# Gathering the experts' tokens with plain fp32 products, one pair of experts at a time

### What is the reference?

```python
def expert_choice_ffn(x, w_router, w_gate_up, w_down):
    cap = EC_CAPACITY_FACTOR * T // N_EXPERTS            # 64
    aff = jax.nn.softmax(jnp.einsum('btd,de->bte', x, w_router), axis=-1)
    gate, idx = lax.top_k(jnp.swapaxes(aff, 1, 2), cap)
    xs = x[bidx, idx]                                    # the gather
    h = jnp.einsum('becd,edf->becf', xs, w_gate_up)      # 1024 -> 2048
    hg, hu = jnp.split(h, 2, axis=-1)
    ye = jnp.einsum('becf,efd->becd', jax.nn.silu(hg) * hu, w_down)
    ye = ye * gate[..., None]
    return jnp.zeros_like(x).at[bidx, idx].add(ye)       # the scatter

x = layer_norm(DN_ALPHA * x + mix, ln1_g, ln1_b)
x = layer_norm(DN_ALPHA * x + expert_choice_ffn(x, ...), ln2_g, ln2_b)
```

### Which lines change?

The gather multiplies X itself, in plain fp32, for one pair of experts (128 slots) at a time; X2H, X2L, the wait for them and the low halves of RTOK are gone. The expert outputs are accumulated in ACC, a tile of its own in the place of X2H, so that X stays whole: the residual is made from X in place by POOL (eight instructions, after the last gather), and DVE adds it to ACC at the start of G7. Where X2L was there are two more ring slots (`RS` = 15), and the two early chunks that lay in X now lie in ACC and are loaded with slots 5 to 7, 13 and 14, one stage of waits earlier. The one-hot matrix, the columns and the token copies are made per pair, which doubles their number and halves their width. LN1R and the second XS buffer move.

```diff
-RS = 13
-EARLY = 2
+RS = 15
-IN_X = (22, 26)
+IN_ACC = (22, 26)
...
+    gathers = {("G", 0, 2): (0, 2, 3), ("G", 0, 6): (0, 4, 5), ("G", 0, 10): (0, 6, 7), ("G", 0, 14): (1, 0, 1, 2, 3),
+               ("G", 1, 2): (1, 4, 5), ("G", 1, 6): (1, 6, 7)}
+    columns_at = {("G", 0, 10): 0, ("G", 1, 10): 1}
+    for g in range(2, LAST, 2):
+        gathers.update({("D", g - 1, 6): (g, 0, 1), ("G", g, 2): (g, 2, 3), ("G", g, 4): (g, 4, 5), ("G", g, 6): (g, 6, 7),
+                        ("G", g, 10): (g + 1, 0, 1, 2), ("G", g, 12): (g + 1, 3, 4, 5), ("G", g, 14): (g + 1, 6, 7)})
+        columns_at.update({("G", g, 8): g, ("G", g + 1, 6): g + 1})
...
-        for r in (5, 6, 7):
+        for r in (5, 6, 7, 13, 14):
             load(ringed[r])
+        for n in IN_ACC:
+            load(n)
...
-        for n in (*ringed[RS - 2:RS], 15, 34, 38, AFTER_LOGITS):
-            load(n)
-        sp.wait_ge(s["x2l"], TT)
-        sp.wait_ge(s["xt_ps"], KT)
-        for n in IN_X:
+        for n in (*ringed[11:13], 15, 34, 38, AFTER_LOGITS):
             load(n)
...
-        pool.wait_ge(gth, KT * QUADS)
-        for t in range(TT):
-            link(nc.gpsimd.tensor_tensor(RES[:, t, :], X2H[:, t, :].bitcast(F32), X2L[:, t, :].bitcast(F32),
-                                         ALU.add))
-        pool.wait_ge(spread1, 2)
-        for t in range(TT):
-            link(nc.gpsimd.tensor_tensor(RES[:, t, :], RES[:, t, :], LN1R[:, 0, :], ALU.mult))
+        pool.wait_ge(gth, KT * E // 2)
         pool.wait_ge(spread1, 4)
         for t in range(TT):
-            nc.gpsimd.tensor_tensor(RES[:, t, :], RES[:, t, :], LN1R[:, 1, :], ALU.add).then_inc(resid, 1)
+            link(nc.gpsimd.tensor_tensor(X[:, t, :], X[:, t, :], LN1R[:, 0, :], ALU.mult))
+            nc.gpsimd.tensor_tensor(X[:, t, :], X[:, t, :], LN1R[:, 1, :], ALU.add).then_inc(resid, 1)
...
+                slot_columns(x)
+                if x < LAST:
+                    dve.wait_ge(gth, KT * (x + 1))
+                    one_hot_tokens(x + 1)
+                else:
+                    dve.wait_ge(acc, 8 * (LAST - 1))
+                    for t in range(TT):
+                        dve.wait_ge(resid, t + 1)
+                        V.tensor_tensor(ACC[:, t, :], ACC[:, t, :], X[:, t, :], ALU.add).then_inc(whole, 1)
                 gated(x)
...
         for _ in range(29):
-            T.matmul(LIN[0][:, :], X2H[:, 0, 0:P], X2H[:, 0, 0:S], start=True, stop=True)
+            T.matmul(LIN[0][:, 0:P], X[:, 0, 0:P], X[:, 0, 0:P], start=True, stop=True)
...
-        pe.wait_ge(s["x2l"], TT)
-
-        def gather(p, d):
+        def gather(g, d):
...
-            if d >= 2:
-                pe.wait_ge(xsc, KT * p + d - 1)
-            o = SB[d % 2][:, 0:QE * CAP]
+            if KT * g + d >= 2:
+                pe.wait_ge(xsc, KT * g + d - 1)
+            o = SB[d % 2][:, 0:2 * CAP]
             for t in range(TT):
...
-                T.matmul(o, X2H[:, t, d * P:d * P + P], OHT[:, t, :], start=t == 0, stop=False)
-                ins = T.matmul(o, X2L[:, t, d * P:d * P + P], OHT[:, t, :], start=False, stop=t == TT - 1)
+                ins = T.matmul(o, X[:, t, d * P:d * P + P], OHT[:, t, :], start=t == 0, stop=t == TT - 1)
             ins.then_inc(gth, 1)
 
-        def columns(p, scattered):
-
-            if scattered:
+        def columns(g, scattered):
+
+            if g % 2:
+                pe.wait_ge(hc, 2 * g)
+            elif scattered:
                 pe.wait_ge(acc, scattered)
-            for j in range(2):
-                for t in range(TT):
-                    ins = T.matmul(TR[1][:, 34 * j:34 * j + 34], OHT[:, t, P * j:P * j + P], RTOK[:, t, :],
-                                   start=t == 0, stop=t == TT - 1)
+            for t in range(TT):
+                ins = T.matmul(TR[1][:, 0:1 + E], OHT[:, t, :], RTOK[:, t, :], start=t == 0, stop=t == TT - 1)
             ins.then_inc(s["cols"], 1)
```

More of the change, by code:

```diff
@@ L135, in build @@
     RAW = at("RAW", R0, [P, 2, KT * UC])
-    RING = [at(f"RING{i}", kb, [P, 2048]) for i, kb in enumerate((*(R0 + 8 * i for i in range(8)), 181.5, 189.5, 197.5, 56, 16))]
+    RING = [at(f"RING{i}", kb, [P, 2048]) for i, kb in enumerate((*(R0 + 8 * i for i in range(8)), 181.5, 189.5, 197.5, 56, 16, 80, 88))]
     ONCE = {n: [at(f"ONCE{n}{h}", kb, [P, 1024]) for h, kb in enumerate(kbs)]
@@ L150, in build @@
     GFIN = at("GFIN", R0 + 24, [P, D])
-    LN1R = at("LN1R", 8, [P, 2, D])
-    RES = at("RES", 64, [P, TT, D])
+    LN1R = at("LN1R", 48, [P, 2, D])
+    ACC = at("ACC", 64, [P, TT, D])
     LGP = at("LGP", 32, [P, S])
@@ L159, in build @@
     X = at("X", 160.5, [P, TT, D])
-    ONCE.update({n: [X[:, 2 * i + h, :] for h in range(2)] for i, n in enumerate(IN_X)})
+    ONCE.update({n: [ACC[:, 2 * i + h, :] for h in range(2)] for i, n in enumerate(IN_ACC)})
     B48 = at("B48", 160.5, [P, 8, 8, 48])
@@ L844, in experts_act @@
         A(LGT[:, :, :], LGT[:, :, :], ACT.Exp).then_inc(s["afp"], 1)
[L845 to L850, removed]
         act.wait_ge(s["af"], 1)
         A(RTOK[:, :, 1:1 + E], LGT[:, :, :], ACT.Copy).then_inc(s["rtok"], 1)
-        for c in (0, 33):
-            A(RTOK[:, :, c:c + 1], CST[:, C_TC:C_TC + TT].unsqueeze(2), ACT.Copy).then_inc(s["rtok"], 1)
+        A(RTOK[:, :, 0:1], CST[:, C_TC:C_TC + TT].unsqueeze(2), ACT.Copy).then_inc(s["rtok"], 1)
         A(LTR[:, :], CST[:, C_LT:C_LT + P], ACT.Identity, scale=-1.0,
@@ L879, in rows_spread, with tokens @@
             A(LN2R[:, q // 2, 512 * (q % 2):512 * (q % 2) + 512], TR[1][:, :], ACT.Copy).then_inc(spread, 1)
[L881 to L886, removed]
+        def tokens(g, ds):
+            for d in ds:
+                act.wait_ge(gth, KT * g + d + 1)
+                bank = SB[d % 2][:, 0:2 * CAP]
+                A(XS[g % 2][:, d, :, :], bank.rearrange("p (e c) -> p e c", e=2), ACT.Identity,
                   scale=LNC[:, 0, d:d + 1], bias=LNC[:, 1, d:d + 1]).then_inc(xsc, 1)
@@ L917, in experts_act @@
                 continue
[L918 to L921, removed]
+            if g == 0:
+                tokens(1, range(4))
+            elif g == 1:
+                tokens(1, range(4, 8))
+            elif g % 2 == 0:
+                tokens(g, range(2, 8))
+                tokens(g + 1, range(8))
             if g == LAST:
@@ L925, in experts_act @@
                     act.wait_ge(whole, t + 1)
-                    A(X2H[:, t, :], X[:, t, :], ACT.Copy).then_inc(s["x2h"], 1)
+                    A(X2H[:, t, :], ACC[:, t, :], ACT.Copy).then_inc(s["x2h"], 1)
                 for q in range(4):
@@ L1238, in hidden @@
             pe.wait_ge(hm, 2 * g + 2)
+            pe.wait_ge(s["colg"], g + 1)
             if scattered:
@@ L1314, in experts_pe @@
                 prev = order[n - 1][:2] if n else None
-            if kind == "G" and x % 2 and 1 < x < LAST and c in (6, 8, 10, 12):
-                for d in (c - 6, c - 5):
-                    gather(x // 2 + 1, d)
-            if (kind, x) == ("D", 1) and c == 6:
-                for d in range(2):
-                    gather(1, d)
-            if (kind, x) in (("G", 0), ("G", 2)) and c in (2, 6, 10):
-                for d in (c // 2 + 1, c // 2 + 2):
-                    gather(x // 2, d)
-                if c == 10:
-                    columns(x // 2, 8 * scattered)
+            for d in gathers.get((kind, x, c), ())[1:]:
+                gather(gathers[kind, x, c][0], d)
+            if (kind, x, c) in columns_at:
+                columns(x, 8 * scattered)
             landed(n)
@@ L1469, in _ @@
                 pool.wait_ge(s["wrp"], 1)
-                for t in range(TT):
-                    if t == EARLY:
-                        pool.wait_ge(s["af"], 1)
-                    pool.wait_ge(s["x2h"], t + 1)
-                    nc.gpsimd.tensor_tensor(X2L[:, t, :], X[:, t, :], X2H[:, t, :].bitcast(F32),
-                                            ALU.subtract).then_inc(s["x2l"], 1)
                 experts_pool(pool, pool_chain.link)
```

108 lines of the change are left out of this document (38 added, 70 removed).

### What does the profiler show before the change?

How to read it: one execution, slowest core, us unless ns; L and a number is a source line. 1 busy time by engine, 2 the same in 40 slices (tenths; PEclk the granted TensorE clock), 3 DMA queues, 4 the chain that set the end, 5 groups by cost and what they waited for, 6 DMA issues and landing times.

```text
span 1590.7 us, 19880 instructions
## 1 busy us (share of the span) xinstructions
PE 1530.7 (96%) x7853; PEld 1069.4 (67%) x7853; DVE 656.0 (41%) x994; ACT 499.4 (31%) x807; POOL 152.1 (10%) x192
## 2 busy tenths in 40 slices
PE   7999999999999999989999999999999999998996
PEld 6788678888888888887777777887534443343333
DVE  6566855344334336575434454376112103104103
ACT  5634644222222215234543443334101010010112
POOL 3000000000000001143101111102000000043101
PEclk9999999999999999999999999999999999999998
DMA  7221233332333326233211112178899999999994
GB/s 217 95 90 54 80 93 83 103 106 81 105 107 87 99 80 191 88 107 107 80 56 65 41 54 80 41 273 329 328 421 421 402 422 422 421 420 421 421 422 181
DMA packets 137787, 305.87 MB, mean 192 GB/s; under 512 B 7553, under 2 KB 97553, under 8 KB 114657
## 3 DMA queue, kind: packets, MB, share of 16 engines
q1 hardware_dynamic: 133616, 294.99, 49.6%
q0 software_dynamic: 3504, 9.11, 2.1%
q10 hardware_dynamic: 576, 0.50, 0.1%
HBM read 298.28 MB, written 4.56 MB: 190 GB/s over the span
## 4 chain that ended last, share of the span: by engine, by line
PE 86%; DVE 5%; DMA 3%; ACT 3%; issue 2%; POOL 0%; POOLq 0%; ACTq 0%; DVEq 0%
PE bank L1278 13%; PE bank L2082 12%; PE bank L2084 12%; PE bank L2083 12%; PE bank L1301 6%; PE bank L2090 4%; PE bank L2092 4%; PE bank L2091 4%; PE bank L2131 2%; PE bank L2232 2%; PE bank L2247 2%; DMA RING<-w_gu 2%; PE bank L2101 2%; PE bank L2103 2%; PE bank L2102 2%
## 5 line engine op out<-in xcount | busy, mean ns | idle before, releaser
L2082 PE MATMUL bank<-XH,WH 128*128 128x512 f32 x768 | 303.6, 395 | 4.1 <-DVE XL L1904 3.0
L2084 PE MATMUL bank<-XH,WL 128*128 128x512 f32 x768 | 299.3, 390 | 0.0
L2083 PE MATMUL bank<-XL,WH 128*128 128x512 f32 x768 | 298.9, 389 | 0.0
L1725 DVE TENSOR_TENSOR WL<-RAW,WH 128x2048 fp32r<-128x2048 f32 (+1 forms) x90 | 191.7, 2130 | 134.4 <-ACT WH L1518 134.4
L1278 PE MATMUL bank<-RING,XS 128*64 128x512 f32 x488 | 219.8, 599 | 7.4 <-DMA RING<-w_gu 4.2
L1279 PE MATMUL bank<-RING,XS 128*64 128x512 f32 x504 | 226.7, 600 | 0.0
L1518 ACT ACTIVATE WH<-RAW 128x2048 fp32r<-128x2048 f32 (+1 forms) x90 | 160.1, 1779 | 135.2 <-PE bank L2092 115.3
L2082 PEld LDWEIGHTS bank<-XH,WH 128*128 128x128 f32 x768 | 144.2, 188 | 36.8 <-issue 2.9
L2084 PEld LDWEIGHTS bank<-XH,WL 128*128 128x128 f32 x768 | 144.2, 188 | 30.5
L2083 PEld LDWEIGHTS bank<-XL,WH 128*128 128x128 f32 x768 | 144.3, 188 | 29.0 <-issue 0.2
L1278 PEld LDWEIGHTS bank<-RING,XS 128*64 128x64 f32 x488 | 64.0, 137 | 137.2 <-issue 132.7
(11 more groups left out here) (374 smaller groups left out, 2328.1 us busy)
## 6 DMA issues: line engine op xcount, KB each, us to landing
RING<-w_gu SPq DMA_DIRECT2D x120, 1024.0 KB, 17.1
RING<-w_down SPq DMA_DIRECT2D x60, 1024.0 KB, 19.2
RAW<-w_in SPq DMA_DIRECT2D x66, 512.0 KB, 4.6
RAW<-w_ffn_in SPq DMA_DIRECT2D x44, 512.0 KB, 4.5
RAW<-w_ffn_out SPq DMA_DIRECT2D x20, 512.0 KB, 4.3
RAW<-w_out SPq DMA_DIRECT2D x16, 512.0 KB, 4.6
RAW<-w_branch SPq DMA_DIRECT2D x24, 256.0 KB, 2.9
RAW<-w_memkv SPq DMA_DIRECT2D x8, 512.0 KB, 4.4
```

The source lines that it names most:

```text
L1725: V.tensor_tensor(WL[:, u % 2, :n], RAW[:, u % 2, :n], WH[:, u % 2, :n].bitcast(F32), ALU.subtract).then_inc(s["w_lo"], 1)
L2082: T.matmul(bank[:, :st.nt], wh[:, k, c], hi, start=k == 0, stop=False)
L2083: T.matmul(bank[:, :st.nt], wh[:, k, c], lo, start=False, stop=False)
L2084: ins = T.matmul(bank[:, :st.nt], wl[:, k, c], hi, start=False, stop=k == st.K - 1)
```

### What were the times without the change?

| what | us |
|---|---|
| median of three runs | 1590.65 (1590.59 to 1590.65) |
| span of the profiled execution | 1590.7 |
| PE busy | 1530.7 (96%) |
| DVE busy | 656.0 (41%) |
| ACT busy | 499.4 (31%) |
| POOL busy | 152.1 (10%) |
| first gather product to first expert product | 1121.15 to 1123.29 |
| mean transfer rate from 1140 on | 417 to 421 GB/s |

### What was predicted before the run?

The prediction took PE to be the bound, with the transfer stream close behind. Its terms, 29.2 + 1.1 + 4.1 - 0.5 - 7.0 - 6.3 = +20.6 on 1590.7, gave 1611 us, likely range 1603 to 1621.

### What happened to the run time?

New time over old: 1.012, so slower.

The changed kernel takes 1609.32 us (median of four runs, 1608.92 to 1611.56); beside it the kernel before took 1590.62 (1589.32 to 1590.65). The ratio is 1.012 with a 95% interval of 1.0107 to 1.0132: slower by 19 us, where 1611 was predicted. The profiled execution of the changed kernel is the slowest of its four (1611.56, span 1609.7); the spans of the other three are 1607.1, 1607.1 and 1607.9. The time of a run is 1.8 us above its span here, so that the profiled execution of the kernel before, with its span of 1590.7, may also be one of the longer ones and not the median: in the two series beside the experiments its spans had medians of 1589.6 and 1589.2. Both traces thus stand some 1 to 2 us above the usual execution.

A forecast was written before the change was run, and what follows sets the result against it.

The forecast's parts named there:

- The bound: Expert stage: PE is the bound beside a saturated transfer stream, their ends within some 10 us of each other.
- The gather: Gather products on PE among the experts: 496 records at 0.112 us and 27 batch changeovers, 60.7 us for 31.5, +29.2.
- Columns: Column products on PE: made 8 times instead of 4, each 8 records at the 0.112 floor, 7.9 us for 3.8, +4.1.
- Cuts: Runs of expert products on PE: eight further interruptions at 0.14 us each, +1.1 us.
- late waits and half clock: PE in G7 to D7: waits for weights, half clock level and longer D7 steps taken away, -7.0 us.
- D4: Expert stage where PE waits 4.6 us for YLM, then runs at half clock: both go as POOL's work moves, -6.3 us.
- Start: Ahead of the first expert product: masks take half of 1.29 us and the first gather 1.9 for 2.14, -0.5 us.
- Loads: Weight transfers: chunks fill the hole at 1095 to 1100, stream 5.0 us ahead, below 421 GB/s somewhere after G2.
- Residual: POOL, DVE and ACT work after the last gather, until G7's first spread row: no added PE wait, range 0 to 4 us.
- The rival of a new wait in G7: POOL holds up DVE's four additions, PE stands 4 to 8 us at the first spread row: 1616 to 1620, chance 15%.
- The stream decides: Rival for the expert stage's end: added PE work hides behind the transfers, time 5.0 us earlier, 1586; chance 5%.
- The loads don't hide: Rival for the gather: each record waits for its own stationary-tile load of 0.191 us, 39 us more, 1650; chance 4%.

The follow-up runs named there:

- e4: The kernel before without its 256 gather products of X2L (low part of x left out of the gather): 1588.92 us, ratio 0.9986.
- e6: The kernel before with POOL's later residual multiplications and additions held until the first scatter product of pair 4: 1590.96 us, ratio 1.0.
- e5: The kernel before with one plain fp32 gather product of 256 columns replacing its two fp32r ones, low part left out: 1608.57 us, ratio 1.0111.
- e1: The changed kernel with 13 ring slots in place of 15: 1609.64 us, ratio 1.0111 to the kernel before.
- e7: The changed kernel with X rounded to fp32r, one fp32r record per gather product, and 13 ring slots: 1591.51 us, ratio 1.0002 to the kernel before.
- e2: The changed kernel with X rounded to fp32r and one fp32r record of 128 columns per gather product: 1585.95 us, ratio 0.9963 to the kernel before.

### Why was the prediction right?

**The bound.** Partly wrong in words, right in the sum. "PE is the bound, even beside a saturated transfer stream" was read from 4.2 us of waits for weights. e4 and e6 show that the kernel before ends on the stream: taking 13.5 us of work or 6.2 us of D4 from PE gave 2.5 us or nothing. Few waits show only that the two bounds are close. What made the forecast hold is the later sentence, that added work comes out less the waits it can absorb.

**The gather, +29.2.** +28.2. The two records for each plain product, 496 of them and 27 batches, are as read from the earlier trace rows. A batch of two d's takes 1.98 or 1.88, one of three 2.88, one of four 3.76: 0.11 for each record and 0.1 to 0.2 for each changeover. The prediction gave every batch the dearer changeover, before (31.5, measured 31.1) and after (60.7, measured 59.3); that is the 1.0 by which the term is too large.

**Columns, +4.1.** +4.1; seven of the eight take 1.0, e.g. 1186.49 to 1187.48, and the one beside a gather 0.9.

**Cuts +1.1, late waits and half clock -7.0, D4 -6.3.** Together -12.2 predicted, -13.9 measured ("all else" in the table). e6 puts D4 at -6.2, and e5, which has no wait for weights either, puts the late waits, the half clock and the longer steps of D7 at -8.1. What remains for the cuts is +0.4 (an estimate, since it joins three kernels). This is the largest error in the sum, 1.7 us: 1.1 in the late waits and 0.7 in the cuts.

**Start, -0.5.** -0.9 from the first transpose for the router to the first expert product, in the kernel after and in e1 alike. The 1.6 us that the traced execution had lost by then belong to no step of the change.

**The total.** +17.5 by these terms, where the prediction had +20.6. No term is far off, but all the misses but 0.1 in D4 point the same way (1.0 in the gather, 0.4 in the start, 1.1 in the late waits, 0.7 in the cuts). That 1611 lies only 1.7 us from the measured 1609.32 is in part chance.

**Loads.** The hole at 1095 is filled as said, and 15 slots are worth nothing (e1). "The transfers fall below 421 GB/s somewhere after G2" holds only in part: they run at 389 from 1140 to 1240, in G0 to D1, and at 365 from 1240 to 1300, in G2 and G3, and then hold 421 to the end. The likely reason, which no run tests, is that the ring is full from the start, earlier than counted, so that SP waits for slots then, and that PE later eats the lead. It cost nothing: e7 and e2 show that the stream lets the stage end within 446.8 us with 13 slots and 441.8 with 15, and PE's work ends it at 464.8.

**Residual, 0 (0 to 4).** 0, narrowly. ACT's copy of the first spread row of G7, which frees the bank for the next one, on ACT's timeline; and on PE's the two spread rows:

```profile
1542.42 0.58 ACT L871 ACTIVATE LN2R<-bank 128x512 f32<-128x512 f32 x1
```

```profile
1538.86 1.12 PE L1231 MATMUL bank<-CST 16*128 16x256 f32 x4
...
1543.50 1.12 PE L1231 MATMUL bank<-CST 16*128 16x256 f32 x4
```

The copy ends at 1543.00 and the next row starts at 1543.50, right behind the expert products ahead of it: 0.5 us of slack where the prediction had counted up to 3. The rival of a new wait in G7 was near, and by the mechanism that it named: the first and the last of DVE's four additions took 2.52 and 3.38 us for 1.2. What kept it from coming true is that only these two met a POOL instruction that had begun before them: the first came 0.9 us into POOL's last residual instruction, the second met none, and the third had begun first (last section). The two lost 3.5 us together, where the rival had counted 8 for four.

**The other rivals.** *The stream decides* would have needed plain products of one record; e2 makes them so, in fp32r, and gives 1586, the time that was worked out for it. *The loads don't hide*: each of the 512 records brings its own load of 0.19 (PEld), and yet they follow at 0.11. The estimate of some 1636 from the Trainium skill's pages "TensorE: Matmul & The Clock Gate" (section "Back-to-back issue gap") and "FP8 and Floating Point Precision" ("TensorE Precision Notes") is not borne out: a plain product of 128 columns takes 0.22 us, not 0.324. The four passes are not refuted by that, since a plain record of 256 columns costs nearly twice an fp32r record (0.22 and 0.12), as two passes in each record would; it is the 81 ns for each pass that this trace doesn't show.

**What beats both kernels** is e2, at 0.9963 of the kernel before, for dropping the part of x below fp32r. With x whole, no kernel that ran here is faster.

### What carries over to other kernels?

Where PE is full beside a saturated stream, add up both: what PE would take without the stream, and the stream without PE. Work taken from the one that isn't late gives next to nothing (13.5 us gave 2.5), and so does a resource for it (two slots, 0 or 5 us by which bound decides). Price TensorE work by records, each at no less than 0.11 us: cutting a product's width from 256 to 128 columns halves a plain record (0.22 to 0.11) but saves next to nothing in fp32r (0.12 to 0.11), so that there batching over more columns is worth as much as leaving out a record.

### What did the runs show of the hardware?

That the price of a product with few columns is a floor, whatever its type, was expected; that 128 columns in fp32r reach it, and cost as much as plain ones (1.93 and 1.98 us for 16 records), was known only as a bound. For a plain record of 128 columns the runs don't tell the floor from the width, since half of the 0.216 at 256 columns is 0.108.

More was unexpected in DVE beside POOL. The four additions of 128x1024 ran with POOL idle in the kernel before, on DVE's timeline:

```profile
1475.86 4.63 DVE L1074 TENSOR_TENSOR X<-X,RES 128x1024 f32<-128x1024 f32 x4
```

That is 1.2 each, with starts 1.16 apart on average. The same in the kernel after, the first, third and last of them on DVE's timeline, and then POOL's beside them (its last residual instruction and the first two of X2L):

```profile
1532.38 2.52 DVE L1052 TENSOR_TENSOR ACC<-ACC,X 128x1024 f32<-128x1024 f32 x1
...
1535.95 1.21 DVE L1052 TENSOR_TENSOR ACC<-ACC,X 128x1024 f32<-128x1024 f32 x1
...
1537.09 3.38 DVE L1052 TENSOR_TENSOR ACC<-ACC,X 128x1024 f32<-128x1024 f32 x1
```

```profile
1531.47 2.35 POOL L818 TENSOR_TENSOR X<-X,LN1R 128x1024 f32<-128x1024 f32 x1
...
1536.07 3.32 POOL L821 TENSOR_TENSOR X2L<-ACC,X2H 128x1024 fp32r<-128x1024 f32 x1 [2.25 <-ACT X2H L921]
...
1539.34 3.36 POOL L821 TENSOR_TENSOR X2L<-ACC,X2H 128x1024 fp32r<-128x1024 f32 x1
```

Read the ends. POOL's first ends at 1533.82, and the addition that was begun in it ends at 1534.90, 1.08 later: its own length, but for 0.1. The addition of 1535.95 starts first and takes 1.21, and POOL's of 1536.07 pays, with 3.32. The last addition ends at 1540.47, 1.08 after POOL's end at 1539.39; POOL's next then ends at 1542.70, 2.23 after it. By these ends each of the two runs whole while the other stands: they take turns instruction by instruction. POOL's four subtractions took 9.27 in the kernel before, where DVE had nothing to do, and 11.26 here. The Trainium skill, page "SBUF — State Buffer", section "SBUF: two separate sides", has this as a rule: an exclusive lock for the whole instruction, and the one that comes second blocks fully. The trace agrees to 0.1 us. A cost of DVE beside POOL is therefore bounded in the cases seen here, the two additions and SS of the earlier trace rows with its 2.0 us: at most one POOL instruction, 2.35 us, for each DVE instruction that meets one. The prediction set SS, with one input in SBUF, beside the page "GPSIMD Engine Reference", section "Specifications". The same row of the Trainium skill names instructions in a 2-port perf mode as well as those with two such inputs; whether SS ran in such a mode, no run here shows.
